# Latent heads of an attention layer: three score banks with scores two tiles ahead, and the query projection by halves of the tokens in one bank

**Profile.** One profiled execution on the slowest core, in us unless ns is written; L12 is line 12 of the kernel. 1 busy time (PEld: TensorE's weight loads), 2 busy tenths in 40 slices (PEclk: granted clock), 3 DMA queues, 4 the chain that ended last, 5 costly groups with the idle time before them and its releaser, 6 DMA issues.

```text
span 3420.5 us, 39355 instructions
## 1 busy us (share of the span) xinstructions
PE 3112.1 (91%) x14844; PEld 2518.7 (74%) x14844; DVE 1256.5 (37%) x1397; ACT 945.6 (28%) x1437; POOL 1079.1 (32%) x857
## 2 busy tenths in 40 slices
PE   5999999899889999998996788899999999889987
PEld 4788777688677888876786555579777877768866
DVE  2452566411121000003435666630556566641112
ACT  2221455311111000001123455530444344420111
POOL 1314111244333444433442100035333332334432
PEclk9869999999999999999998799999999999889999
DMA  3102000211221111112112000023322222231122
GB/s 114 31 10 76 25 22 25 80 46 46 95 90 37 46 48 48 46 52 81 45 55 80 13 13 13 13 73 102 102 56 74 77 68 71 62 129 49 46 93 79
DMA packets 101421, 199.42 MB, mean 58 GB/s; under 512 B 13761, under 2 KB 30913, under 8 KB 100801
## 3 DMA queue, kind: packets, MB, share of 16 engines
q1 hardware_dynamic: 61344, 111.70, 11.2%
q10 hardware_dynamic: 39968, 86.18, 7.5%
HBM read 153.80 MB, written 31.46 MB: 54 GB/s over the span
## 4 chain that ended last, share of the span: by engine, by line
PE 80%; DVE 11%; ACT 5%; issue 2%; DMA 1%; POOL 1%; ACTq 0%; DVEq 0%; POOLq 0%; SPq 0%
PE ps L286 30%; PE ps L268 14%; PE ps L302 12%; PE ps L1434 7%; PE ps L824 3%; PE ps L855 1%; PE ps L1727 1%; PE ps L840 1%; ACT ps L764 1%; DVE mla_ptl L788 1%; PE ps L842 1%; PE ps L841 1%; DVE norm_xn L385 1%; PE ps L1146 1%; DVE htl L397 1%
## 5 line engine op out<-in xcount | busy, mean ns | idle before, releaser
L2387 POOL TENSOR_TENSOR wh<-raw,zeros 128x512 fp32r<-128x512 f32 x426 | 462.5, 1086 | 2281.9 <-PE ps L286 718.3
L2389 POOL TENSOR_TENSOR wl<-raw,wh 128x512 fp32r<-128x512 f32 x426 | 616.3, 1447 | 33.4
L286 PE MATMUL ps<-hth,wh 128*128 128x512 f32 x1216 | 483.5, 398 | 9.8 <-ACTq L174 9.8
L286 PE MATMUL ps<-hth,wl 128*128 128x512 f32 x1216 | 482.6, 397 | 0.0
L286 PE MATMUL ps<-htl,wh 128*128 128x512 f32 x1216 | 482.4, 397 | 0.0
L268 PE MATMUL ps<-wh,hth 128*128 128x512 f32 (+3 forms) x832 | 310.2, 373 | 39.8 <-DVEq L244 29.0
L268 PE MATMUL ps<-wl,hth 128*128 128x512 f32 (+3 forms) x832 | 307.9, 370 | 0.0
L268 PE MATMUL ps<-wh,htl 128*128 128x512 f32 (+3 forms) x832 | 307.7, 370 | 0.0
L286 PEld LDWEIGHTS ps<-hth,wh 128*128 128x128 f32 x1216 | 229.5, 189 | 67.0 <-ACTq L174 10.9
L286 PEld LDWEIGHTS ps<-hth,wl 128*128 128x128 f32 x1216 | 229.6, 189 | 56.2
L286 PEld LDWEIGHTS ps<-htl,wh 128*128 128x128 f32 x1216 | 229.3, 189 | 56.5
(11 more groups left out here) (387 smaller groups left out, 5566.8 us busy)
## 6 DMA issues: line engine op xcount, KB each, us to landing
raw<-in_stream_dram SPq DMA_DIRECT2D x426, 256.0 KB, 2.6
dil_stg<-dil_stg ACTq DMA_DIRECT2D x96, 128.0 KB, 2.4
vd_dram<-dil_stg ACTq DMA_DIRECT2D x8, 768.0 KB, 4.4
dil_sz<-vd_dram ACTq DMA_DIRECT2D x12, 512.0 KB, 4.3
norm_x<-in_x_dram ACTq DMA_DIRECT2D x8, 512.0 KB, 7.6
heads_raw<-heads_dram ACTq DMA_DIRECT2D x8, 512.0 KB, 7.9
norm_x<-in_x_dram ACTq DMA_DIRECT2D x1, 4096.0 KB, 13.5
x_dram<-norm_x ACTq DMA_DIRECT2D x8, 512.0 KB, 5.6
```

Source lines behind the costliest of these rows:

```text
L286: ins = nc.tensor.matmul(ps[:, bank + half, :], w[:, j % 2, c:c + P], a[:, k, HALF * half:HALF * half + HALF], start=first and q == 0, sto ...
L2387: nc.gpsimd.tensor_tensor(wh[:, s, :], raw[:, s, :], zeros[:].to_broadcast([P, HALF]), ALU.add).then_inc(w_hi, 1)
L2389: nc.gpsimd.tensor_tensor(wl[:, s, :], raw[:, s, :], wh[:, s, :], ALU.subtract).then_inc(w_split, 1)
```

**Old kernel.**

| | us |
|---|---|
| median of 3 runs | 3418.84 (3418.55 to 3420.47) |
| profiled execution, its own time | 3422.3 |
| span of the profile | 3420.5 |
| PE busy in the span | 3112.1 (91%) |
| DVE busy | 1256.5 (37%) |
| ACT busy | 945.6 (28%) |

**Reference program.**

```python
def mla_attention(c_q, c_kv, k_rope, positions, q_norm_g, kv_norm_g, w_uq, w_ukv):
    q = (rmsnorm_2(c_q, q_norm_g) @ w_uq).reshape(B, S, MLA_HEADS, MLA_QK_DIM)
    q = jnp.concatenate([q[..., :MLA_NOPE_DIM], rope(q[..., MLA_NOPE_DIM:], positions)], axis=-1)
    q = q * (MLA_QK_DIM ** -0.5)
    kv = (rmsnorm_2(c_kv, kv_norm_g) @ w_ukv).reshape(B, S, MLA_HEADS, MLA_NOPE_DIM + MLA_V_DIM)
    k_nope, v = kv[..., :MLA_NOPE_DIM], kv[..., MLA_NOPE_DIM:]
    k_pe = rope(k_rope[:, :, None, :], positions)
    k = jnp.concatenate([k_nope, jnp.broadcast_to(k_pe, (B, S, MLA_HEADS, MLA_ROPE_DIM))], axis=-1)
    ...
    def one_block(q_blk):
        s = jnp.einsum('bqhd,bkhd->bhqk', q_blk, k).astype(jnp.float32)
        p = jax.nn.softmax(s, axis=-1).astype(v.dtype)
        return jnp.einsum('bhqk,bkhd->bqhd', p, v)
```

**Patch.** Longer runs of removed lines are left out below, since they stand above. The scores go round three banks, and TensorE makes those of tile s+2 in slot s (LEAD, RING); the output product still is that of tile s. The third bank comes from the projection, which now has one bank: queries and keys are projected by halves of the tokens (512), each half once VectorE has taken the low part of the half before. The copies, rotation products and low parts go from 1024 columns to two of 512, spread over slots of their own. The maxima of a head's second unit are one slot later, and the row of its first unit one slot earlier. The values, which were projected ahead of everything, are projected in slots -19 and -7, and their weight units come behind head 0's; the stage begins at slot -20 in place of -16.

```diff
-    for j in range(2):
-        unit(*[rows(ukv, 0, 128 * h + 64, 64) for h in range(4 * j, 4 * j + 4)])
     for h in range(8):
         c = 96 * h
         unit(*[np.concatenate([rows(uq, k, c, 96), rows(uq, k, c + 80, 16), rows(uq, k, c + 64, 16)], 1) for k in range(2)], rows(ukv, 0, 128 * h, 64))
+        for j in range(2 if h == 0 else 0):
+            unit(*[rows(ukv, 0, 128 * i + 64, 64) for i in range(4 * j, 4 * j + 4)])
...
-            HEADS, PROJ, MAX, OUT = 8, 2, 4, 6
+            HEADS, PROJ, MAX, OUT, LEAD, RING = 8, 2, 4, 6, 1, 2
...
...
+                    g = s + self.LEAD
+                    if 0 <= g < G:
+                        steps_p.append(f"st{g}")
+                        steps_a += [f"hi{g}", f"p{g}"]
...
-                return ps[:, g % 2, self.units[n].tiles[j].at:HALF]
+                return ps[:, g % self.RING, self.units[n].tiles[j].at:HALF]
...
...
+                        if g >= self.RING:
+                            p.wait(act, f"pv{g - self.RING}")
...
-                        if g >= 2:
-                            v.wait(pe, f"lo{g - 2}")
+                        if g >= self.RING:
+                            v.wait(pe, f"lo{g - self.RING}")
...
-            MX_AT, ROW_AT = ((-7, -6, -5, -4), (0, 1, 2, 3)), (-2, 5)
+            LEAD, RING, PROJ = 2, 3, 3
+            MX_AT, ROW_AT = ((-7, -6, -5, -4), (1, 2, 3, 4)), (-3, 5)
             def __init__(self, scope, lat):
                 self.lat = lat
                 units = [Unit(0, HALF * qb, HALF, [KeyTile(k, 0) for k in range(NT)], [(S, None)] * 4) for qb in range(2)]
                 def prep(s):
...
+                    at = lambda d, *steps: [f"{step}.{h}" for h in self.at(d, s) for step in steps]
+                    four = lambda slot, step: [f"{step}.{b}" for b in range(4)] if s == slot else []
+                    return (flat(four(-18, "w0"), at(-17, "qn0", "qp0"), at(-11, "qn1"), at(-9, "qp1", "kh0"), at(-8, "kh1"), four(-6, "w1")),
+                            flat(at(-19, "ta0", "tb0"), four(-18, "wl0"), at(-18, "x0"), at(-17, "ql0"), at(-16, "qm0"),
+                                 at(-11, "ta1", "tb1"), at(-10, "x1", "ql1"), at(-9, "qm1", "kl0"), at(-8, "kl1"), four(-6, "wl1")),
+                            flat(at(-20, "q0"), ["tt", "tk"] if s == -20 else [], ["v0"] if s == -19 else [], at(-16, "q1"), at(-9, "k0"), at(-8, "k1"), ["v1"] if s == -7 else []))
+                super().__init__("mla", 2, units, -20, MLA_SCALE, (["tb", "kp0", "kp1"], ["kq0", "kq1"], []), prep)
...
-                return (4, 5, 6, 7)[b] if j == 0 else (2, 3, 0, 1)[b]
+                return (0, 1, 2, 6 + j)[b]
...
             def act_first(self, act):
                 a, v, p = self.a, self.v, self.p
                 act.wait_ge(self.fixed, 2)
...
                 p.wait(act, "tk")
                 a.did(nc.scalar.activation(self.TB[64:128, :], ps[64:128, 4:6, :].rearrange("p a b -> p (a b)"), ACT.Copy), "tb")
                 for b in range(2):
...
             def act_prep(self, act, s):
                 a, v, p = self.a, self.v, self.p
-                for h in self.at(-12, s):
-                    p.wait(act, f"q.{h}")
+                copy = lambda out, x: nc.scalar.activation(out, x, ACT.Copy)
+                cols = (slice(0, HALF), slice(HALF, S))
+                if s == -18:
+                    p.wait(act, "v0")
+                    for b in range(4):
+                        a.did(copy(self.v_pair(self.Vh, 0, b), self.v_made(0, b)), f"w0.{b}")
+                for h in self.at(-17, s):
+                    p.wait(act, f"q0.{h}")
                     if h >= 2:
                         p.wait(act, f"st{self.per * h - 17}")
...
+                    a.did(copy(self.Qh[0:64, h % 2, cols[0]], ps[0:64, self.PROJ, :]), f"qn0.{h}")
+                    v.wait(act, f"x0.{h}")
+                    a.did(copy(self.Qh[64:96, h % 2, cols[0]], self.T[64:96, :]), f"qp0.{h}")
+                for h in self.at(-11, s):
+                    p.wait(act, f"q1.{h}")
+                    a.did(copy(self.Qh[0:64, h % 2, cols[1]], ps[0:64, self.PROJ, :]), f"qn1.{h}")
+                for h in self.at(-9, s):
+                    v.wait(act, f"x1.{h}")
+                    a.did(copy(self.Qh[64:96, h % 2, cols[1]], self.T[64:96, :]), f"qp1.{h}")
+                    p.wait(act, f"k0.{h}")
+                    a.did(copy(self.Kh[0:64, h % 2, cols[0]], ps[0:64, self.PROJ, :]), f"kh0.{h}")
                 for h in self.at(-8, s):
-                    p.wait(act, f"k.{h}")
-                    a.did(nc.scalar.activation(self.Kh[0:64, h % 2, :], self.projected(0, 64), ACT.Copy), f"kh.{h}")
+                    p.wait(act, f"k1.{h}")
+                    a.did(copy(self.Kh[0:64, h % 2, cols[1]], ps[0:64, self.PROJ, :]), f"kh1.{h}")
+                if s == -6:
+                    p.wait(act, "v1")
+                    for b in range(4):
+                        a.did(copy(self.v_pair(self.Vh, 1, b), self.v_made(1, b)), f"w1.{b}")
...
+                nc.vector.memset(self.Kh[96:97, :, :].bitcast(F32), 1.0).then_inc(self.fixed, 1)
+                nc.vector.memset(self.Vh[:, :, :, 64].bitcast(F32), 1.0).then_inc(self.fixed, 1)
...
+            def dve_prep(self, dve, s):
+                a, v, p = self.a, self.v, self.p
+                tt = nc.vector.tensor_tensor
+                cols = (slice(0, HALF), slice(HALF, S))
+                nope, pe_, rot, T = ps[0:64, self.PROJ, :], ps[64:96, self.PROJ, :], ps[96:128, self.PROJ, :], self.T[64:96, :]
+                def products(h, n):
+                    p.wait(dve, f"q{n}.{h}")
+                    if n == 0:
+                        a.wait(dve, "tb")
+                    if n or h:
+                        v.wait(dve, f"qm0.{h}" if n else f"qm1.{h - 1}")
+                    v.did(tt(pe_, pe_, self.TB[64:96, cols[n]], ALU.mult), f"ta{n}.{h}")
+                    v.did(tt(T, rot, self.TB[96:128, cols[n]], ALU.mult), f"tb{n}.{h}")
+                def total(h, n):
+                    v.wait(dve, f"tb{n}.{h}")
+                    v.did(tt(T, pe_, T, ALU.add), f"x{n}.{h}")
+                def low(h, n):
+                    a.wait(dve, f"qn{n}.{h}")
+                    v.did(tt(self.Ql[0:64, h % 2, cols[n]], nope, self.Qh[0:64, h % 2, cols[n]], ALU.subtract), f"ql{n}.{h}")
+                def low_rotated(h, n):
+                    a.wait(dve, f"qp{n}.{h}")
+                    v.did(tt(self.Ql[64:96, h % 2, cols[n]], T, self.Qh[64:96, h % 2, cols[n]], ALU.subtract), f"qm{n}.{h}")
+                def low_keys(h, n):
+                    a.wait(dve, f"kh{n}.{h}")
+                    v.did(tt(self.Kl[0:64, h % 2, cols[n]], nope, self.Kh[0:64, h % 2, cols[n]], ALU.subtract), f"kl{n}.{h}")
+                def values(j):
                     for b in range(4):
                         a.wait(dve, f"w{j}.{b}")
                         v.did(tt(self.v_pair(self.Vl, j, b), self.v_made(j, b), self.v_pair(self.Vh, j, b), ALU.subtract), f"wl{j}.{b}")
...
+                for h in self.at(-19, s):
+                    products(h, 0)
+                if s == -18:
+                    values(0)
+                for h in self.at(-18, s):
+                    total(h, 0)
+                for h in self.at(-17, s):
+                    low(h, 0)
+                for h in self.at(-16, s):
+                    low_rotated(h, 0)
                 for h in self.at(-11, s):
...
+                    products(h, 1)
                 for h in self.at(-10, s):
...
+                    total(h, 1)
+                    low(h, 1)
+                for h in self.at(-9, s):
+                    low_rotated(h, 1)
+                    low_keys(h, 0)
                 for h in self.at(-8, s):
-                    a.wait(dve, f"kh.{h}")
-                    v.did(tt(self.Kl[0:64, h % 2, :], self.projected(0, 64), self.Kh[0:64, h % 2, :], ALU.subtract), f"kl.{h}")
+                    low_keys(h, 1)
+                if s == -6:
+                    values(1)
...
-                a, v, p = self.a, self.v, self.p
+                pass
+            def unit_of(self, h):
+                return h + 2 if h else 0
+            def project(self, u, begins, c, width, ks, half):
                 C = dict(h=self.lat.CTh, l=self.lat.CTl)
                 W = dict(h=wh, l=wl)
...
+                for k in ks:
+                    for q, (m, r) in enumerate((("h", "h"), ("l", "h"), ("h", "l"))):
+                        ins = nc.tensor.matmul(ps[0:width, self.PROJ, :], W[m][:, u % 2, c + P * (k % 2):c + P * (k % 2) + width],
+                                               C[r][:, k, HALF * half:HALF * half + HALF], start=k == ks[0] and q == 0, stop=k == ks[-1] and q == 2)
+                        if begins and k == ks[0] and q == 0:
+                            ins.then_inc(begun, 1)
+                return ins
+            def tables(self, pe):
                 pe.wait_ge(self.staged, 7)
-                v.wait(pe, "wl0.3")
```

(102 more changed lines are left out.)

14 lines of the change are left out of this document (1 added, 13 removed).

**Estimate beforehand.** TensorE was taken to have the most work, 283.3 of 330 us, with idle time from waits on the others. Gains of 40 and 5 us, less 3 and 6, gave -36 us: 3382 us, range 3362 to 3402.

**Effect.** The kernel needs nearly the same time, 0.41% less.

The changed kernel takes 3404.32 us (3397.39 to 3408.9, 6 runs) against 3419.65 us of the kernel before on the same chips: a ratio of 0.9959, with a 95% interval of 0.9947 to 0.9971. That is 15 us faster; the forecast was 36, and 3404 us lies just above its range.

The account below looks back on a forecast made before the run.

Parts of the forecast that it names:

- Another tile's matmuls hide the exponentials and the low part; 22 of 27 us come back.: Ahead of the output product (L840): scores two tiles ahead cover ScalarE's and VectorE's work, recovering 22 of 27 us idle.
- The other reason given for it: VectorE's rotation: half-size steps hold up the low parts less; no size of its own, part of the 40 us recovered.
- 9 of the 11 us ahead of the key projection come back.: Ahead of L1727, where the key projection waits for rotation and low parts on VectorE: 9 of 11 us idle recovered.
- 5 more of the idle time, 3 us back for VectorE.: Tiles' stretch: 5 us of remaining idle time recovered; 3 us lost to added VectorE work and dense slots holding TensorE.
- 9 of 13 us from the clock.: TensorE's mean clock of 0.96 costs about 13 us of the 330; 9 of these are recovered.
- The start gets 6 us longer.: Ahead of the first scores: single-bank relay at clock 0.63 and late split of the second values' weights, 6 us in all.
- The way to the other side: One projection bank, four hand-overs a head: TensorE stops 1.5 us each, 48 us, about 3430 us; chance of slower 0.04.

**Why the direction was right and the size wrong.**

The forecast was 36 us faster (3382 us, range 3362 to 3402); measured were 15 us (3404.3 us). The sign was right; the size was not. The main cause of the 15 us: all of the change but the second tile ahead (projection and rotation in halves, their steps in slots of their own, maxima and rows in other slots) shortens the run of the 128 tiles by some 31 us, and that gain is cut by two costs of the same change, 5 us from the second tile ahead and 11.5 us at the start. With scores only one tile ahead, and all else as changed, the run of tiles takes 296.0 us in place of 326.8; with two tiles ahead it takes 301.2.

The term that was mis-sized is TensorE's idle time in the run of tiles: 36 us of it were to come back (22, 9 and 5), and 12 did, from 46.7 us to 34.5. The waits ahead of the output product fell by 26.6 us, and those ahead of scores, maxima and projection rose by 14.4.

- **"Another tile's matmuls hide the exponentials and the low part; 22 of 27 us come back."** The wait itself went further than that, from 27.1 to 0.5 us ahead of the output product. As a gain of the lead it failed: with one tile ahead the kernel is no slower, 3401.9 us against 3404.3. This is the main step that failed. The other reason given for it, that half-size rotation steps hold up the low parts less, fits better: with one tile ahead the wait was already down to 10.9 us. The lead was treated as if it touched only the output product; it also brings scores a slot nearer to everything that feeds them. The row of a head's second unit (its maxima, turned, which ScalarE copies in beside the queries) is made in slot 5, and the unit's first scores, formerly in slot 7, now come in slot 6, ahead of anything that could cover ScalarE's copy: the idle time ahead of the first score matmul rose from 5.7 to 16.8 us.
- **"9 of the 11 us ahead of the key projection come back."** In sum none did: 11.2 us before, 11.7 after, of which 8.7 stand ahead of the keys and 2.9 at the new hand-over ahead of the queries' second half. Halving did not part the projection from the steps that feed it: the tile's low part, the sum and the queries' low part follow each other on VectorE (0.69 + 0.69 + 0.68 us) behind ScalarE's exponentials, and TensorE is back after three groups of matmuls. In this kernel it is a matter of order, not of VectorE's capacity. With the second unit's maxima and row a slot earlier and the second half's rotation a slot earlier the kernel takes 3385.7 us, 19 us less, with VectorE as busy as before (222.8 us in that stretch). Either move alone gains nothing (3405.5 and 3408.0 us): with the row's stop taken away the projection's grew from 11.7 to 17.3 us, and the rotation without the row's move lands on the slot of the maximum that the row waits for. In both, the mean clock in the run of tiles fell as well, from 1.00 to 0.98 and 0.97. With both moves the second tile ahead is worth 9 us of stretch.
- **"5 more of the idle time, 3 us back for VectorE."** The other waits grew: those ahead of the maxima from 2.9 to 5.7 us, and those ahead of the scores from 5.7 to 16.8 as told. The 1 us a head of more VectorE work was sized well enough: 221 us in the tiles' stretch became 224.
- **"9 of 13 us from the clock."** The mean granted clock of the stretch rose from 0.96 to 0.99, and TensorE's busy time there fell by 12 us (283.3 to 271.5, over nearly the same matmuls). Before, matmuls took 0.63 us in place of 0.39 for a while behind four of the seven stops at the key projection; after, behind none. This term was about right, though the forecast gave no reason for 9 of the 13.
- **"The start gets 6 us longer."** It got 11.5 longer in the changed kernel's trace and 10 in five others with the same start. With the values and their weights put first again the start shrinks by 5.7 us (4 against those five) and the time to 3398.3 us. The other 5.8 us stay in that kernel, which keeps the relay of halves through one bank and the new order of the maxima; which of them it is stays open. I had priced the split of the weights (1.04 + 1.30 us) but not the second values' own matmuls, which stand behind it: from the last key projection to the first maximum it is 8 us in the trace after.
- **The way to the other side**, a stop of 1.5 us at each of four hand-overs a head, did not come: only two of the four stop TensorE much, some 0.4 and 1.24 us a head.

How much of the 31 us comes from the halves, how much from the single slots and how much from the new places of maxima and rows was not separated.

The Trainium skill, "Perfetto Trace Analysis", section "Optimizing Scalar/DVE Operations", says that breaking up instructions can let work complete sooner where ScalarE and VectorE are not saturated but make bubbles on other engines. The trace agrees: VectorE was busy 221 of 330 us, and with the steps halved and spread and one tile ahead the wait ahead of the output product fell from 27.1 to 10.9 us. The Trainium skill, "Perfetto Trace Analysis", section "Matmuls", has independent groups of matmuls rotate through PSUM banks so that one's evacuation overlaps the next; here a third bank with a second tile ahead gained 9 us only once the row and the low parts had moved as well, and cost 5 without that.

**What to carry to other kernels.**

When one step of a software pipeline is pulled a slot forward, list everything that feeds that step and pull it forward too; otherwise the wait that the lead removes comes back at the next feeder. Of several stops in one chain, one taken away alone can gain nothing, since the next one takes up part of its time and a longer stop can cost clock, so that the moves have to be tried together before either is judged. Work that is moved to the head of a stage should be priced with all that then stands behind it, not with the transfer or split alone.

**What the runs showed that was not expected.**

A wait that vanishes from the list of waits is not yet time gained: 27 us of waits ahead of the output product were gone in the changed kernel, and the kernel with one tile ahead, which still had 10.9 of them, was as fast. TensorE's matmul row also hides short waits: with one tile ahead it shows 10.9 us ahead of the output product, the weight loads 40.9 us, as the modelled end of a matmul (0.39 us at starts 0.23 us apart) covers a gap of some 0.15 us. The length of the run of tiles was the measure to trust.

One stop can also be two costs. In the kernel that differs from the changed one only by an earlier slot for the second unit's maxima and row, the matmuls took 0.63 us in place of 0.39, at the lower clock, soon after three of the seven 2.0 us stops at the projection; TensorE was busy 2.8 us longer in the run of tiles, which is part of why that run gained nothing. That the stop brought the clock down is read from the order in time; the changed kernel, whose stops are 1.2 to 1.4 us long and stand some 4 us apart, stayed at the higher level but for the first 2 us of its run of tiles.
